# Score matmuls of a chunked gated recurrence: from 128 x 128 blocks to 64 x 64 blocks on two column halves of the array

**Profile.** How to read it: one execution, slowest core, us unless ns; L and a number is a source line. 1 busy time by engine, 2 the same in 40 slices (tenths; PEclk the granted TensorE clock), 3 DMA queues, 4 the chain that set the end, 5 groups by cost and what they waited for, 6 DMA issues and landing times. The chain is left out here.

```text
span 2432.9 us, 32512 instructions
## 1 busy us (share of the span) xinstructions
PE 2351.7 (97%) x11828; PEld 1946.2 (80%) x11828; DVE 1478.5 (61%) x2012; ACT 967.1 (40%) x1537; POOL 384.7 (16%) x498
## 2 busy tenths in 40 slices
PE   5999999999999999999999999999999999899998
PEld 3788887666787788888888888888888887687776
DVE  6766543765444766634556656666666666656555
ACT  4333322644433433333344444444444443542323
POOL 0111000000000111100034433333333333000000
PEclk8999999999999999999999999999999999999999
DMA  6766543221233667633311111111121111122221
GB/s 265 239 216 211 194 140 103 74 70 52 61 94 97 206 210 228 203 113 97 95 44 53 61 53 53 53 61 52 53 61 53 58 64 44 57 78 87 87 87 53
DMA packets 69429, 254.01 MB, mean 104 GB/s; under 512 B 7616, under 2 KB 7744, under 8 KB 69312
## 3 DMA queue, kind: packets, MB, share of 16 engines
q1 hardware_dynamic: 51312, 186.82, 24.3%
q0 software_dynamic: 18000, 65.56, 8.0%
HBM read 250.25 MB, written 2.10 MB: 104 GB/s over the span
## 5 line engine op out<-in xcount | busy, mean ns | idle before, releaser
L208 PE MATMUL ps<-hH,wh 128*128 128x512 f32 x1648 | 661.1, 401 | 4.9 <-DVE wl L204 2.2
L204 DVE TENSOR_TENSOR wl<-raw,wh 128x1024 fp32r<-128x1024 f32 x331 | 410.8, 1242 | 393.2 <-ACT wh L199 390.1
L210 PE MATMUL ps<-hH,wl 128*128 128x512 f32 x1648 | 643.7, 391 | 0.0
L209 PE MATMUL ps<-hL,wh 128*128 128x512 f32 x1648 | 642.9, 390 | 0.0
L199 ACT ACTIVATE wh<-raw 128x1024 fp32r<-128x1024 f32 x331 | 348.3, 1053 | 256.2 <-PE ps L210 188.3
L208 PEld LDWEIGHTS ps<-hH,wh 128*128 128x128 f32 x1648 | 310.1, 188 | 71.4 <-issue 11.1
L210 PEld LDWEIGHTS ps<-hH,wl 128*128 128x128 f32 x1648 | 309.7, 188 | 66.4
L209 PEld LDWEIGHTS ps<-hL,wh 128*128 128x128 f32 x1648 | 310.3, 188 | 63.6 <-issue 3.8
L1879 POOL TENSOR_TENSOR XR<-XR,fp 128x512 f32<-128x512 f32 x112 | 143.2, 1278 | 572.0 <-ACT KQ L1574 572.0
L535 POOL DMA_DIRECT2D araw<-in_ada x120 | 63.7, 531 | 874.9 <-ACT rs L264 367.3
L1704 DVE TENSOR_TENSOR XL<-XL,fp 128x512 f32<-128x512 f32 x112 | 134.6, 1202 | 9.1 <-ACT KQ L1574 9.1
(11 more groups left out here) (368 smaller groups left out, 3812.3 us busy)
## 6 DMA issues: line engine op xcount, KB each, us to landing
raw<-in_ws SPq DMA_DIRECT2D x331, 512.0 KB, 3.5
araw<-in_ada POOLq DMA_DIRECT2D x120, 512.0 KB, 5.0
praw<-in_ada SPq DMA_DIRECT2D x16, 512.0 KB, 10.5
xin<-in_x SPq DMA_DIRECT2D x1, 2048.0 KB, 9.2
out_x<-xout SPq DMA_DIRECT2D x1, 2048.0 KB, 6.4
cin<-in_ctx POOLq DMA_DIRECT2D x1, 1024.0 KB, 5.5
cst<-in_const SPq DMA_DIRECT2D x1, 512.0 KB, 3.4
mask<-in_mask POOLq DMA_DIRECT2D x1, 512.0 KB, 3.6
```

The lines of the kernel that those rows point to most:

```text
L204: dve.tensor_tensor(wl[:, j, :], raw[:, j, :], wh[:, j, :].bitcast(F32), ALU.subtract).then_inc(lo_ready, 1)
L208: pe.matmul(o, a_hi, b_hi, start=start, stop=False, **kw)
L209: pe.matmul(o, a_hi, b_lo, start=False, stop=False, **kw)
L210: return pe.matmul(o, a_lo, b_hi, start=False, stop=stop, **kw)
```

**Timings so far.**

- timed runs, median: 2435.46 us
- profiled execution, its own time: 2434.57 us
- span of the profiled execution: 2432.9 us
- granted TensorE clock over the span: 0.99
- PE (matmul) busy: 2351.7 us, 97%
- PEld (weight load) busy: 1946.2 us, 80%
- DVE, ACT, POOL busy: 61%, 40%, 16%
- L1339 PE MATMUL ps<-KQ, x896: 118.9 us busy, 277 ns mean
- L1339 PEld LDWEIGHTS ps<-KQ, x896: 113.4 us busy, 192 ns mean
- L1711 DVE COPY_PREDICATED, x128: 94.4 us busy, 737 ns mean

**Task.**

```python
CHUNK = 64
def step(S, inp):                                   # one chunk of one head
    qc, kc, vc, gc = inp
    b = jnp.cumsum(gc, axis=-2)
    diff = b[..., :, None, :] - b[..., None, :, :]
    decay = jnp.exp(jnp.where(causal, diff, -jnp.inf))
    scores = jnp.einsum('bhtc,bhtsc,bhsc->bhts', qc, decay, kc)
    o = (jnp.einsum('bhts,bhsv->bhtv', scores, vc)
         + jnp.einsum('bhtc,bhcv->bhtv', qc * jnp.exp(b), S))
    ...
```

**Modification.** Each chunk's score matmul (128 key columns as weights, 128 query columns streamed) becomes two of 64 by 64. The first takes the chunk's keys 0 to 63 and writes PSUM partitions 0 to 63, the second takes the keys 64 to 127 and writes partitions 64 to 127. For levels 0 to 6 each half of the keys meets its own half of the queries; for the last level (blocks of 64) it meets the other half. The other two 64 x 64 blocks of a chunk are not written. A call has 8 matmuls of the program where it had 4.

```diff
             for c in range(4):
-                r = slice(c * P, (c + 1) * P)
-                last = pe.matmul(ps[:, 6 + j % 2, r], kt_[:, r], qt_[:, r], start=True, stop=True, skip_group_check=True)
+                for half in range(2):
+                    s0, t0 = c * P + half * 64, c * P + (1 - half if j == NL else half) * 64
+                    last = pe.matmul(ps[half * 64:half * 64 + 64, 6 + j % 2, t0:t0 + 64], kt_[:, s0:s0 + 64], qt_[:, t0:t0 + 64],
+                                     start=True, stop=True, skip_group_check=True)
             last.then_inc(h_sc, 1)
```

**After the run.** The edit hardly moved the run time (-0.24%).

The changed kernel takes 2428.02 us (median, 2427.4 to 2431.85), the kernel before 2434.28 us (2433.7 to 2435.91) on the same chip: 6.3 us less; the ratio over all runs is 0.9976 with a 95% interval of 0.9965 to 0.9987. The profiled execution took 2427.56 us, its span 2425.9 us against 2432.9.

A forecast was written before the change was run, and what follows sets the result against it. The prediction took TensorE to bound the recurrence. From 2435 us it subtracted 56 for overlapping halves and added 26 for width changes and 8 for data not ready, giving 2413 us, within 2390 to 2461 us.

The forecast's parts named there:

- TensorE bounds the recurrence: In the recurrence, TensorE is busy 100 of 100 us, so time follows what the score calls occupy it.
- The two column halves work side by side, so a call saves 0.44 us: In the score calls, matmuls of different column halves overlap and a chunk takes half the time: 56 us saved in all.
- A change of width costs 0.1 us, 0.2 us a call, 26 us in all: Around each score call, switching between full-width and half-width matmuls costs 0.1 us each way, 26 us in all.
- Some 8 us are lost because the next level's data is not always ready: Between levels, the next level's scaling on VectorE and ScalarE is not always ready: some 8 us lost.
- The strongest other side: no overlap, and the changes of width alone are paid, 2461 us: In the score calls, loads or issue set the pace, nothing is saved: 2461 us; slower by over 0.2% had chance 0.35.

**Why the predicted direction was right and the size was wrong.**

The main cause of the small gain: half-width score matmuls do halve the array's time, by 0.43 us a call (0.46 us where it was 0.89), but each run of them between full-width matmuls pays a fixed price of about 0.35 us, and the 128 calls form 119 such runs (nine calls follow another one with nothing between). That gives 55 us saved and 42 us paid; most of the rest goes to new waits. The kernel went from 2434.28 to 2428.02 us, 6.3 us less, where the forecast was 2413 us, 22 us less.

**TensorE bounds the recurrence.** Right. It was busy 100 us of 100 before and 99 us after, and adding matmuls to a call adds to the time: with every call's matmuls doubled (0.47 us a call, 128 calls, 60 us in all) the kernel took 2476.77 us, 49 us more than the changed one. Part of the other 11 us is seen: the wait for GpSimd told below is gone from that kernel's trace.

**The two column halves work side by side, so a call saves 0.44 us.** Right, in mechanism and in size. The second of two adjacent calls adds 0.46 us in the first head, where it added 0.89 before. With the same matmuls ordered half by half, so that most neighbours share a half, the call grew by 0.27 us and the kernel took 2455.91 us, 28 us more than with the halves alternating. Alternation is the gain; without it the change would have cost 21 us. The Trainium skill says the same of the array in "TensorEngine Tiling (Array Packing)", section Key Properties: different tiles can execute weight loads and matmuls in parallel. The runs here agree: loads and matmuls of 64 columns both advance at 0.029 us when the halves alternate.

**A change of width costs 0.1 us, 0.2 us a call, 26 us in all.** This is the step that failed. It was read from one place in the attention of the kernel before, as 0.09 us of delay on the way in and a remainder of 0.16 us over the whole run, and was rounded down to 0.1 us for each; the delay of the wide matmul behind the run was left out. The single matmuls of the changed kernel show four parts. The first narrow matmul starts 0.10 us late. The second pair starts 0.05 us late (0.107 us after the first, where later pairs stand 0.058 us apart). The next wide matmul starts 0.15 us after the last narrow one instead of 0.06. And the one behind it comes 0.33 us later instead of 0.23. Together that is about 0.35 us, the same with 4, 16 or 32 narrow matmuls in the run. The trace of before had it all. Behind the half-width run in the attention the loads of the next wide matmuls stand at

```profile
579.27 0.30 PEld L718 LDWEIGHTS ps<-kT,qT 128*128 128x128 f32 x2 [0.17 <-issue]
579.81 0.19 PEld L718 LDWEIGHTS ps<-kT,qT 128*128 128x128 f32 x1 [0.24 <-issue]
580.24 1.06 PEld L718 LDWEIGHTS ps<-kT,qT 128*128 128x128 f32 x5 [0.24 <-issue]
```

A load starts here with each matmul. The first matmul holds the array from 579.27 to 579.81, 0.54 us, the second, of the same shape, to 580.24, 0.43 us. These 0.1 us and the 0.25 us that were seen make the 0.35 us.

The direct proof is the kernel in which only one of the four chunks was narrow: 2463.54 us, 28 us slower than before. It paid the whole price, 42 us, and got a quarter of the gain, 14 us. The forecast had priced the term at 0.2 x 128 = 26 us; it measures 0.35 x 119 = 42 us. These 16 us are the miss, 2413 against 2428; the other terms nearly hold. The same page of the Trainium skill, same section, states that changing the tiling mode drains TensorE. The traces agree, with the 0.35 us above as the price for there and back, and with weight loads that no longer start ahead of the matmul before.

**Some 8 us are lost because the next level's data is not always ready.** About right in sum: 55 us saved and 42 us paid leave 13, and 6 were gained, so some 7 us were lost. The waits read from the traces come to about 8 us, in four places, and only some of them are waits for the scores' own data:

- In heads 1 to 4 (counted from 0) TensorE now overtakes GpSimd and waits 0.65 us a head ahead of the transposes of the context keys, 2.6 us in all. Ahead of the same transposes it did not wait before.
- In the same heads the second of two adjacent calls now waits 0.19 us for ScalarE, 0.8 us in all. With both waits these heads save only 0.15 us of 50.67, while the first, without them, saves 1.0 us.
- In heads 5 to 14 the call of level 3 takes 0.99 to 1.12 us, where it took 0.88 to 0.95, so it loses time instead of gaining, some 2 us over the ten heads against the other calls. What follows this call is a projection that waits for VectorE's last update of the residual stream (xT), and VectorE has not become faster. One head, before and after:

```profile
1544.64 1.39 DVE L1745 SCALAR_TENSOR_TENSOR xT<-ps,cols,xT 128x512 f32<-128x512 f32 x2
1545.18 1.13 PE L1339 MATMUL ps<-KQ 128*128 128x128 f32 x8 [0.26 <-issue]
...
1546.10 0.19 PEld L208 LDWEIGHTS ps<-hH,wh 128*128 128x128 f32 x1
```

```profile
1542.25 1.40 DVE L1747 SCALAR_TENSOR_TENSOR xT<-ps,cols,xT 128x512 f32<-128x512 f32 x2
1542.65 0.69 PE L1340 MATMUL ps<-KQ 128*64 128x64 f32 x16 [0.26 <-issue]
...
1543.71 0.19 PEld L208 LDWEIGHTS ps<-hH,wh 128*128 128x128 f32 x1 [0.52 <-issue]
```

The trace puts the idle time down to issue. But the load begins 0.07 us after the end of the update (1546.03 and 1543.65 here) in all ten heads of both kernels. And with the calls doubled, or not alternating, the update ends 0.3 to 0.6 us before the call does, and there is no pause.

- In the head before the last the last four calls stand together, with no projection between them, and TensorE waits for data among them, before the change and after it. That head took 54.60 us against 53.92, where the saved and paid time alone would have made it 1.7 us shorter: 2.4 us lost. Part of it is the clock. Behind these waits TensorE was granted half its clock (0.50, 1.2 GHz) from 2006 to 2010 us of the changed kernel, and from 2012 to 2014 us of the kernel before.

None of these was isolated by a run: moving the transposes that wait for GpSimd back made the kernel 14 us slower, mostly through a new wait for ScalarE.

**The strongest other side: no overlap, and the changes of width alone are paid, 2461 us.** It did not happen, as the halves overlap. The kernel with the halves not alternating, 2456 us, comes near that time by luck: it kept part of the overlap and paid more for the changes of width. With no overlap at all and 42 us paid it would have been some 2476 us (an estimate, 2434 + 42).

The profiled spans differ by 7.0 us, the medians by 6.3. Some of that span difference is not the change's: right after the last head the profile of before has TensorE at half of its granted clock (1.2 GHz) for 3 us, behind a wait of 1.9 us, and the profile of after has not. The tables by stretch, before and after:

```profile
2076.00:2079.00 3.00, 3.00 (x16) 3.00 (x16) 0.00 (x0) 0.00 (x0) 0.00 (x0) 0.52 0.00 0
```

```profile
2070.00:2073.00 3.00, 3.00 (x22) 2.29 (x20) 0.00 (x0) 1.22 (x2) 0.00 (x0) 1.00 0.00 0
```

The number ahead of the last two is the granted clock, 0.52 and 1.00. Both executions have the same wait ahead of it, and only one the fall, so it is not laid to the change. From the last score call to the end the span before is 1.3 us longer; 3 us at half speed lose about as much.

**What to carry to other kernels.**

Splitting a matmul into column halves pays by the length of the run, not by the matmul. Count the runs, price each at what the trace shows (0.35 us here, for in and out), and compare it with half of the run's array time; here the break-even was a run of about seven wide f32 matmuls of 128 columns (0.35 us against 0.054 us saved by each), and the calls had eight. Issue the halves alternately, and gather narrow work into few long runs where the data allows it. When pricing the change from a trace, read on to the second wide matmul behind the narrow run, as its delay is part of the price. And where the time saved is small, look at what TensorE waits for next: here waits took about half of the 13 us that were left.

**What was unexpected of the hardware.**

- The price of a half-width run falls in four places, none above 0.10 us: some 0.10 us before its first matmul, 0.05 us before its second pair, 0.09 us before the next wide matmul and 0.10 us before the one behind. (Behind a full-width f32 call that last wide matmul is 0.09 us late too, but there the one ahead of it starts only 0.03 us after the call's last matmul, so all eight still average 0.11 us.)
- Half-width f32 matmuls of 64 columns are 0.058 us apart on one half of the array. When they alternate between the halves, two start within 0.01 us of each other, which makes 0.029 us each, exactly double the pace. With the halves issued one after the other three pairs of a call still overlapped, so that order lost 0.27 us of the 0.43 us and not all of it.
- A run of only 4 narrow matmuls pays the same 0.35 us as one of 32.
